# Projecting the first unit inside the opening stage, and ranking tokens in half lists, in an encoder layer with a mixture of experts

### What does this kernel compute?

```python
h = rmsnorm(x, norm_mix)
na_q, na_k, na_v, d_q, d_k, d_v = split(h @ w_in)       # 1024 x 3072
x = x + concat([neighbourhood_attention(...),           # 8 heads of 64
                diff_attention(...)]) @ w_out           # 4 heads of 128, rotary
# expert choice, for prompt and sample apart
hf = rmsnorm(x, norm_ffn)
affinity = softmax(hf @ w_router, axis=-1)              # 16 experts
gate, idx = top_k(affinity.T, 2 * n_tok // 16)          # 130 tokens (prompt), 66 (sample)
ye = (silu(hf[idx] @ w_gate) * (hf[idx] @ w_up)) @ w_down * gate
x = x.at[idx].add(ye)
y = rmsnorm(x, final_norm)[:, 16:]
```

### What was edited?

Three things. Stage A is written out tile by tile, each engine waiting for one tile instead of a pair, and the first unit's projection is issued within it: a chunk of columns (three tiles) is projected to v, q and k once its tiles are ready; loads of tiles and weights alternate, and the rotary tables are loaded later. Stage C is written out too, with the tail tile first; the prompt's list is kept as two half lists on different partitions, of which eight rounds are found between the tiles of stage C, and nine rounds for the halves and the sample together behind it. The two sorted half lists are then merged: the second one is reversed by a product with a flipped identity, and position by position the larger of the two is kept. Last, the first weight load waits for `wo_lo` instead of the last logits, and its buffers are released at VectorE's start.

```diff
+PART = (N_PROMPT + N_META) // 2
+LANES = 80
+ROUNDS_P = -(-CAP_P // 8)
+ROUNDS_S = -(-CAP_S // 8)
+EARLY = ROUNDS_P - ROUNDS_S
...
+        def chunk_of(uu, n):
+            return (n % 3, n // 3) if uu == 0 else (n // 4, n % 4)
...
# SyncE
-            for j in range(3):
-                load_w(0, j)
+            load_w(0, 0)
+            sp.dma_start(pmask[:, :], pair_mask).then_inc(pmask_in, 16)
+            load_x(2)
+            load_w(0, 1)
+            load_x(3)
+            load_w(0, 2)
+            load_x(4)
             sp.wait_ge(fill_ready, 1)
             for h, n, rows in FILLS:
...
             def load_w(uu, j):
-                if uu > 0:
+                if uu == 1:
+                    sp.wait_ge(pj_ready, NCH - 2 + j + CREDIT)
+                elif uu > 1:
                     sp.wait_ge(pj_ready, NCH * (uu - 1) + 4 * (j + 1) + CREDIT)
...
-            sp.wait_ge(lg_ready, NT)
+            sp.wait_ge(wo_lo_done, KD)
             with sp.Fori(0, N_EXP) as e:
...
# ScalarE
+            squares(0)
+            squares(1)
+            for j in range(3):
+                split_wq(0, j)
+                squares(j + 2)
+                h_part(j)
             act.wait_ge(fill_in, 16 * len(FILLS))
             for n in range(NCH):
+                if n + 5 < NT:
+                    squares(n + 5)
+                if n < NT - 4:
+                    h_part(n + 3)
+                if n == NT - 5:
+                    h_part(n + 4)
                 evac(0, n, 6 + n % 2)
...
# VectorE
+            for t in range(NT + 2):
+                if t < NT:
+                    a_norm(t)
+                if 0 <= t - 2 < NT:
+                    h_rest(t - 2)
+                if 0 <= t - 1 < NT:
+                    a_scale(t - 1)
+                if 1 <= t <= 3:
+                    split_wq(0, t - 1)
+                if t in (5, 8, 11):
+                    evac_v(0, (t - 5) // 3)
...
+            def best_eight(r, lanes):
+                own.settle(dve)
+                top = top_v[0:lanes, 8 * r:8 * r + 8]
+                own.mark(dve.max(top, aff[0:lanes, :]))
+                own.settle(dve)
+                own.mark(dve.max_index(top_i[0:lanes, 8 * r:8 * r + 8], top, aff[0:lanes, :]))
+                own.mark(dve.match_replace(aff[0:lanes, :], top, aff[0:lanes, :], -1.0))
...
+            for T in range(NT):
+                h2_columns(T)
+                if T + 2 < NT:
+                    mix_lo(T + 2)
+                softmax_rows(T)
+                if T + 3 < NT:
+                    heads_scaled(T + 3)
+                if T == PT + 1:
+                    prompt_rows()
+                if PT + 1 <= T < NT - 2:
+                    first = (T - PT - 1) * EARLY // 2
+                    for r in range(first, first + EARLY // 2):
+                        best_eight(r, 48)
+                if T + 2 < NT:
+                    residual(T + 2)
...
-            for r in range(-(-CAP_P // 8)):
-                top = top_v[:, 8 * r:8 * r + 8]
-                own.mark(dve.max(top, aff[:, :]))
...
+            for r in range(EARLY, ROUNDS_P):
+                best_eight(r, LANES)
...
+            own.mark(dve.tensor_tensor(wins[:, :, :], gateT[:, :, :], theirs[:, :, 1, :], ALU.is_ge))
+            own.mark(dve.tensor_tensor(rowT[:, :, :], rowT[:, :, :], theirs[:, :, 0, :], ALU.subtract))
+            own.settle(dve)
+            own.mark(dve.tensor_tensor(rowT[:, :, :], rowT[:, :, :], wins[:, :, :], ALU.mult))
+            own.mark(dve.tensor_tensor(gateT[:, :, :], gateT[:, :, :], theirs[:, :, 1, :], ALU.max))
+            own.settle(dve)
+            own.mark(dve.tensor_tensor(rowT[:, :, :], rowT[:, :, :], theirs[:, :, 0, :], ALU.add))
...
-            dve.sem_inc(lo_done, NRAW)
...
# TensorE
-            pe.wait_ge(h_ready, NT)
+            for t in range(3):
+                a_tile(t)
             for n in range(NCH):
+                if n < NT - 4:
+                    a_tile(n + 3)
+                if n == NT - 5:
+                    a_tile(n + 4)
+                if n % 3 == 0:
+                    pe.wait_ge(h_ready, min(n + 3, NT) if n < 9 else NT)
                 for half in range(2):
                     project(0, n, half, 6 + n % 2, 2)
-                if 0 <= n - 1 < 4:
-                    v_rows(0, n - 1)
+                if n % 3 == 1:
+                    v_rows(0, n // 3)
...
+            for hh, rows in ((0, HS), (1, rest)):
+                off = 2 * BANK + 2 * hh * N_EXP
+                ins = pe.matmul(ps[0:HS, off:off + 2 * N_EXP], flip[0:rows, hh * HS:(hh + 1) * HS],
+                                rivalsT[0:rows, hh, :, :], start=True, stop=True)
```

More of the change, by code:

```diff
@@ L199, in build @@
         after_w = R.off
-        qTs = [R(f"qT{b}", [P, NTOK]) for b in range(2)]
+        qTs, kTs = [R("qT0", [P, NTOK])], []
         fill_off = R.off
-        kTs = [R(f"kT{b}", [P, NTOK]) for b in range(2)]
+        kTs += [R("kT0", [P, NTOK])]
+        late_off = R.off
+        qTs += [R("qT1", [P, NTOK])]
+        kTs += [R("kT1", [P, NTOK])]
         mix = R("mix", [P, MIXR, P])
+        after_mix = R.off
         vT = R("vT", [P, QMAX])
+        cos_off = R.off
         cos = R("cos", [P, N_PROMPT + N_META])
         sin = R("sin", [P, N_PROMPT + N_META])
+        after_sin = R.off
         swp = R("swp", [P, QMAX])
@@ L447, in _, with load_x @@
             sp.dma_start(lam4[:, :, :], lambdas.partition_broadcast(P)).then_inc(const_in, 16)
[L449 to L457, removed]
+            def load_x(t):
+                b, rows = t % 2, x_rows(t)
+                if t >= 2:
+                    sp.wait_ge(xn_ready, t - 1 + CREDIT)
+                sp.dma_start(xt[0:rows, b, :], x_all[t * P:t * P + rows, :]).then_inc(x_in[b], 16)
+            for t in range(2):
+                load_x(t)
             def load_w(uu, j):
-                if uu > 0:
+                if uu == 1:
+                    sp.wait_ge(pj_ready, NCH - 2 + j + CREDIT)
+                elif uu > 1:
                     sp.wait_ge(pj_ready, NCH * (uu - 1) + 4 * (j + 1) + CREDIT)
@@ L491, in _ @@
             half = KW // 2
[L492 to L510, removed]
+            load_x(6)
+            sp.wait_ge(fill_in, 16 * len(FILLS))
+            edge(0, 0, half, 0)
+            diagonal(0, half, QW - half, 0, half - 1)
+            load_x(7)
+            diagonal(1, 0, QW, 0, half - 1)
+            load_x(8)
+            diagonal(2, 0, half + 1, half, half - 1)
+            edge(2, half + 1, QW - half - 1, KW)
+            load_x(9)
+            load_x(10)
+            sp.wait_ge(diag_in, 16 * DIAGS)
+            src = bass.AP(tensor=full_h, offset=(PADR + 4) * WIN,
+                          ap=[[FROWS * WIN, 3 * QW], [ROFF * WIN, NA_HEADS], [1, KH * WIN]])
+            dst = bass.AP(tensor=band_h, offset=4 * WIN,
+                          ap=[[NA_HEADS * BROWS * WIN, 3 * QW], [BROWS * WIN, NA_HEADS], [1, KH * WIN]])
+            sp.dma_start(dst, src).then_inc(band_in, 16)
+            load_x(11)
+            load_x(12)
             def load_bias(i):
@@ L635, in _ @@
             sp.wait_ge(df_sq, DS * UNITS + CREDIT)
[L636 to L645, removed]
-            sp.wait_ge(lg_ready, NT)
+            for T in range(2):
+                c_loads(T)
+            sp.dma_start(flip[:, :], flip_in).then_inc(flip_rows, 16)
+            for T in range(NT):
+                if T + 2 < NT:
+                    c_loads(T + 2)
+                c_stores(T)
+            sp.wait_ge(wo_lo_done, KD)
             with sp.Fori(0, N_EXP) as e:
@@ L689, in _, with squares, h_part @@
             act.activation(lam_e[:, :], lam_s[:, :], ACT.Exp).then_inc(lam_exp, 1)
-            def a_tile(b, count, rows):
-                act.wait_ge(x_in[b], count)
+            def squares(t):
+                b, rows = t % 2, x_rows(t)
+                if t >= 2:
+                    act.wait_ge(rstd_ready, t - 1 + CREDIT)
+                act.wait_ge(x_in[b], 16 * (t // 2) + 16)
                 act.activation(junk[0:rows, b, :], xt[0:rows, b, :], ACT.Square,
                                scale=D ** -0.5, accum_out=ms[0:rows, b, :]).then_inc(ss_ready, 1)
[L696 to L704, removed]
+            def h_part(t):
+                b, rows = t % 2, x_rows(t)
+                act.wait_ge(h_scaled, t + 1 + CREDIT)
+                copy(hT_hi[:, :, t * P:t * P + rows], h_full[:, b, :, 0:rows]).then_inc(h_hi_done, 1)
             def split_wq(uu, j):
@@ L711, in split_wq @@
                     copy(wq_hi[:, j, ks, :], wqkv[:, j, ks, :]).then_inc(wq_hi_done, 1)
[L713 to L722, removed]
             def evac(uu, n, bank):
-                which, c = order(uu)[n // 4], n % 4
+                slot, c = chunk_of(uu, n)
+                which = order(uu)[slot]
                 c0, c1 = QCOLS[c]
@@ L769, in _ @@
                         evac(u + 1, s - 1, 6 + (s - 1) % 2)
-                    if u == 0 and s == 2:
-                        split_wq(1, 2)
```

(203 more changed lines are left out.)

232 lines of the change are left out of this document (110 added, 122 removed).

### Where does the old version spend its time?

The page is one execution under the profiler, slowest core; times in us unless marked ns, Lnnn a source line. Parts: engine busy times, 40 slices in busy tenths (PEclk is TensorE's granted clock), DMA queues, the critical chain, the costliest instruction groups (busy, mean ns, idle before and its releaser), DMA issues.

```text
span 3292.2 us, 50201 instructions
## 1 busy us (share of the span) xinstructions
PE 2999.3 (91%) x19541; PEld 2802.1 (85%) x19541; DVE 1901.7 (58%) x2985; ACT 1482.0 (45%) x2506; POOL 168.6 (5%) x177
## 2 busy tenths in 40 slices
PE   3999999998987996199999999999999999999993
PEld 3988888776864785199999999999999999999993
DVE  5123235655656224776676667667666766766672
ACT  3233323333334221165565556556555655655562
POOL 1000000000001000001000100100000011011001
PEclk7999999999988897599999999999999999999996
DMA  4222221101011331377777777777777777777774
GB/s 142 75 71 68 70 68 32 36 27 31 23 61 42 104 126 51 109 233 225 235 239 228 235 225 242 227 234 237 228 235 228 239 231 230 239 227 235 230 226 169
DMA packets 637750, 528.05 MB, mean 160 GB/s; under 512 B 30742, under 2 KB 618550, under 8 KB 637538
## 3 DMA queue, kind: packets, MB, share of 16 engines
q1 hardware_dynamic: 629346, 499.38, 48.4%
q0 software_dynamic: 8192, 25.70, 3.8%
HBM read 472.28 MB, written 40.79 MB: 156 GB/s over the span
## 4 chain that ended last, share of the span: by engine, by line
PE 61%; issue 31%; DVE 3%; DMA 2%; POOL 1%; ACT 1%; SPq 1%; ACTq 0%; DVEq 0%; POOLq 0%
PE ps L1760 37%; PE ps L1761 17%; PE ps L1687 5%; DMA xt<-x_all_dram 1%; PE ps L1805 1%; DVE top_i L1328 1%; DVE top_v L1326 1%; DVE aff L1329 1%; PE ps L1754 1%; DMA raw<-w_up_dram 0%; PE ps L1705 0%; POOL rstd L1818 0%; DMA y_dram<-yo 0%; POOL rstd_d L1818 0%; DVE x L1268 0%
## 5 line engine op out<-in xcount | busy, mean ns | idle before, releaser
L1760 PE MATMUL ps<-xe,w_hi 128*128 128x392 f32 x4096 | 1195.2, 364 | 8.0 <-DVE xe L1371 8.0
L1761 PE MATMUL ps<-xe,w_lo 128*128 128x196 f32 x4096 | 1034.1, 252 | 0.0
L1358 DVE TENSOR_TENSOR w_lo<-raw,w_hi 128x2048 fp32r<-128x2048 f32 x384 | 875.7, 2284 | 11.6 <-ACT w_hi L683 11.6
L1761 PEld LDWEIGHTS ps<-xe,w_lo 128*128 128x128 f32 x4096 | 783.8, 191 | 0.0
L1760 PEld LDWEIGHTS ps<-xe,w_hi 128*128 128x128 f32 x4096 | 769.9, 188 | 8.3 <-DVE xe L1371 8.3
L683 ACT ACTIVATE w_hi<-raw 128x2048 fp32r<-128x2048 f32 x384 | 732.1, 1911 | 92.0 <-DMA raw<-w_gate_dram 75.3
L1760 PE MATMUL ps<-hid,w_hi 128*128 128x392 f32 x2048 | 609.4, 366 | 0.0
L1761 PE MATMUL ps<-hid,w_lo 128*128 128x196 f32 x2048 | 516.8, 252 | 0.0
L1761 PEld LDWEIGHTS ps<-hid,w_lo 128*128 128x128 f32 x2048 | 391.4, 191 | 0.0
L1760 PEld LDWEIGHTS ps<-hid,w_hi 128*128 128x128 f32 x2048 | 384.5, 188 | 0.0
L1391 DVE TENSOR_TENSOR gusum<-ps,part 128x392 f32<-128x392 f32 x256 | 145.1, 567 | 394.5 <-ACT part L683 394.5
(11 more groups left out here) (167 smaller groups left out, 3214.3 us busy)
## 6 DMA issues: line engine op xcount, KB each, us to landing
raw<-w_gate_dram SPq DMA_DIRECT2D x128, 1024.0 KB, 5.3
raw<-w_up_dram SPq DMA_DIRECT2D x128, 1024.0 KB, 5.2
raw<-w_down_dram SPq DMA_DIRECT2D x128, 1024.0 KB, 5.4
wqkv<-w_in_dram SPq DMA_DIRECT2D x24, 512.0 KB, 3.9
xt<-x_all_dram SPq DMA_DIRECT2D x12, 512.0 KB, 4.8
v_na<-v SPq DMA_DIRECT2D x64, 96.0 KB, 2.3
mixed_heads<-mix SPq DMA_DIRECT2D x96, 64.0 KB
mixs<-mixed_heads SPq DMA_DIRECT2D x12, 512.0 KB, 4.9
```

The lines of the kernel that those rows point to most:

```text
L1358: dve.tensor_tensor(w_lo[:, n % NW, :], raw[:, n % NRAW, :], w_hi[:, n % NW, :].bitcast(f32), ALU.subtract).then_inc(lo_done, 1)
L1760: pe.matmul(out, w_hi[:, slot, cols], x.rearrange("p h n -> p (h n)"), start=first, stop=False)
L1761: return pe.matmul(out[:, 0:SLOTS], w_lo[:, slot, cols], x[:, 0, :], start=False, stop=last)
```

### What were the times without the change?

| what | value |
|---|---|
| time, median of 3 (lowest to highest) | 3298.07 us (3295.13 to 3308.86) |
| the profiled execution's time, and its span | 3294.05 us, 3292.2 us |
| TensorE matmul busy | 2999.3 us (91%) |
| VectorE busy | 1901.7 us (58%) |
| ScalarE busy | 1482.0 us (45%) |
| DMA moved, mean rate | 528.05 MB, 160 GB/s |

### What happened to the run time?

The edit saved 2.6% of the run time.

| | before | after |
|---|---|---|
| time, median of 4 (lowest to highest) | 3298.19 us (3295.13 to 3308.86) | 3215.93 us (3211.96 to 3217.46) |
| ratio, 95% interval | | 0.9743 [0.9719, 0.9767] |
| the profiled execution's time, and its span | 3294.05 us, 3292.2 us | 3214.47 us, 3212.6 us |

The account below looks back on a forecast made before the run. The prediction took TensorE to bound the kernel, but to wait where the change acts. Gains of 27 us (opening), 37 us (routing) and 8 us (weight load) sum to 72 us, giving about 3227 us, range 3206 to 3249 us.

Parts of the forecast that it names:

- The opening stage: At the kernel's start, the first unit's projection begins once three tiles are ready, near 24 us: net gain of 27 us.
- the end of the merged stage: Where transposes and first projection share TensorE: 52 us of projection, some 17 us of transposes, about 6 us extra, ending near 100 us.
- ten tiles of transposes: TensorE's transposes left when the projection starts in the opening stage, at 3.42 us a pair: some 17 us.
- The strongest rival: TensorE stays at lower clock in the opening, ending near 164 us; early rounds stall output projection: about 3320 us; slower 0.02.
- The 3 us given back for late weights: After the opening stage, the value windows and second unit's weights come late and give back about 3 us.
- The ranking: In the routing, half lists make rounds about 2.2 us, eight move into the output projection, nine remain: a gain of 37 us.
- The merge: In the routing, merging the two half lists adds about 4 us.
- the delay of 4 us: In the output projection, the early ranking rounds placed between its tiles should delay that stage by about 4 us.
- The early weight load: Before the first expert matmul, load no longer waits for routing; splits and gather contention drop out: 22.2 to 14 us, gain 8 us.

### Why was the prediction right, and where its terms were off?

The prediction was 3227 us in a range of 3206 to 3249 us, a gain of 72 us in three terms; the time is 3215.93 us, 82 us less than before, ratio 0.9743 [0.9719, 0.9767]. That the total came so near is partly luck: against the sum, the opening stage and the ranking gained 9.5 and 4.9 us more, the attention took 3 us more than was set aside and the weight load gained 3.3 us less. **The main cause** is that TensorE stands still for less at two places: the attention's first scores come at 93.5 us instead of 133.0 us, because the first unit's projection now fills the waits of the opening stage, and 20.0 us of ranking rounds stand behind the output projection instead of 64.8 us. Together they are 84.3 us of the traces' difference, and small gains and losses elsewhere come to 4.7 us of loss, which leaves the 79.6 us between the two spans. The opening stage put alone into the kernel before took 3263.85 us against 3304.81 us, ratio 0.988 [0.9862, 0.9898]; so about half of the gain is its own.

- **The opening stage, 30 us forecast (27 us with the next term taken off), 39.5 us measured.** The forecast was that the first unit's projection starts near 24 us among the tiles' transposes, and that both end near 100 us. The mechanism held: with the projection put behind the tile-by-tile stage again, the first scores came 29.0 us later. The mis-sized term was the end of the merged stage, about 100 us in the forecast and 92.5 us in the trace. The forecast charged ten tiles of transposes with 17 us, taken from a stage where TensorE mostly waits and a pair of tiles took 3.42 us; among the projection's matmuls a tile's eight transposes took 1.03 us, and the nine tiles that remained took 9.0 us. With the stage tile by tile but the projection behind it a tile's eight took 1.97 us again. From 40 to 80 us of the kernel before, where TensorE is busy 15.9 us, the granted clock was 0.54, near the lower of its two levels (1.2 GHz); from 33.5 to 92.5 us of the changed kernel, where it is busy 57.8 of 59.0 us, it was 1.00, the full level (2.4 GHz). The strongest rival, that TensorE stays at the lower clock through the merged stage, did not come. The Trainium skill, "TensorE: Matmul & The Clock Gate", section "What's actually happening", states that the clock of the array is gated to half its rate by how busy the engine has been; the trace agrees, with 1.97 us against 1.03 us for the same eight transposes. The start was later than forecast (27.7 us, not 24 us), which took 4 us back, and the old projection ended near 132 us, not 130 us. The forecast saw only the overlap as a gain; but 10.5 us of the 39.5 us were there with no overlap at all, mostly because the tile-by-tile stage has its last tile ready at 65.9 us instead of 76.0 us.
- **The 3 us given back for late weights.** The step that failed is the cause it named: the second unit's weights and the value windows, which now load late, showed as a wait of 0.8 us, and the first unit's attention, during which they load, took 99.0 us instead of 98.6 and 97.7 us in two traces. The attention as a whole took 934 us instead of 928 us in the first trace of the kernel before and 930 us in a second one; six traces with the new opening lie at 934 to 938 us. Most of that, 4 to 7 us, is in the sixth of its eight units, at a mean granted clock of 0.91 to 0.92 instead of 0.94. No run separated the change from the scatter of single executions, and by the medians the opening stage put alone into the kernel before gained 41 us, as if nothing were given back. So why that unit takes longer stays open.
- **The ranking, 37 us forecast, 41.9 us measured.** A round of half lists was put at 2.2 us and took 2.22 us; the nine that remain take 20.0 us, as forecast. The merge was put at 4 us more and took 2.9 us. The step that failed is the delay of 4 us which the early rounds were to cause in the output projection: they cause none. With all 17 rounds behind that stage it took 222.1 us up to its last residual addition, with eight of them inside it 222.0 us, and the move was worth their whole 17.7 us (the other 27.1 us of the 44.8 us come from the shorter lists): the rounds run while TensorE is in the 24 matmuls of the next tile's product, and VectorE, done with them, still waits 1.6 and 2.8 us in the two tiles for the end of that product before it adds the residual. The output projection as written out, with the tail tile first, is 3.7 us shorter (no run separates the two), but a full tile now comes last and the ranking starts 3.5 us later behind it, so this cancels.
- **The early weight load, 8 us forecast, 4.7 us measured.** The forecast was that the load's splits and its contention with the gather drop out; half of that failed. The splits of the weights do leave the path: with the load as before, the first expert matmul came 11.2 us behind the start of the gathered rows' transposes instead of 4.5 us. But the gather was not freed: from the copy of the indices on GpSimd, which starts it, to the first transpose it took 12.9 us, and 10.9 us with the late load. The splits that VectorE does right behind the ranking release buffers, and the next loads of 1 MB start 2.5 us after the index copy. With those held back until the gather had landed it took 8.7 us, and the first expert matmul came 13.2 us behind the index copy instead of 17.4 us. The other part of the gather, its issue on GpSimd, ended 5.4 us after the index copy while VectorE splits weights, and 3.7 us after it with the late load, where VectorE doesn't; whether the splits cause this, no run shows. The Trainium skill, "DMA: Bandwidth & Descriptors", section "Queues, rings and completion order", states that each DMA engine takes packets in turn from the queues that have work for it; the trace agrees in so far as the gather takes 12.9 us beside the loads against 8.7 us without; the turns themselves no run shows.

### What carries over to other kernels?

A stage that waits on loads, norms and transposes can take in the first product that depends on it, chunk by chunk; cost the work that moves at the rate it has in a busy engine, not at the rate of the stage that waited. Rounds of a serial search can be hidden piece by piece under a stage that another engine bounds, if the next instruction on the path comes later than they end: here eight rounds of 2.2 us cost nothing. An earlier prefetch frees the path only up to the next prefetch it triggers; look at what is released just when a short, urgent transfer starts.

### What did the runs show of the hardware?

The first gather of 196 rows of 4 KB took 8.7 us from the index copy to the first transpose with no weight load beside it, 10.6 to 11.3 us beside the first weight loads, and 12.6 to 12.9 us beside the loads that follow the splits. These figures hold two things: from the end of its issue on GpSimd to the first transpose it took 3.4 us with no load and 6.8 to 7.5 us beside either set of loads, and the issue ended 3.7 us after the index copy where VectorE stood still and 5.4 us after it where VectorE split weights. The finding of eight maxima took 1.24 us over 1040 elements on 48 partitions, and over 528 elements 0.70 us on 48 and 0.71 us on 80 partitions; so the length of the lists counted, and 32 more partitions cost nothing to speak of. A tile's eight transposes took 1.97 us in a stage where TensorE mostly waits and 1.03 us among dense matmuls at a granted clock of 1.00.
